# Loads, roundings, waits and the last chunks of a stage, reordered in a one-core encoder layer

## The chip, the cores and the metric

The kernel runs as one program on one core of a Trainium2 chip. The metric is the device time of one execution in microseconds (us). The kernel before takes 1930.33 us, the median of three runs (1929.38 to 1931.54). Besides, one execution was profiled; it took 1929.59 us, and its trace spans 1927.8 us from the first to the last instruction.

## The reference

One layer over 640 tokens (512 of a new stream, 8 x 16 of running streams) with model width 1024, all in fp32:

```python
x = layer_norm(ALPHA * x + 0.5 * swiglu(x, ffn1_w_up, ffn1_w_down), ln1_g, ln1_b)
h, new_buf, S_new = mixer(x, pos, conv_buf, S0, w_in, conv_w, w_conv_br, w_ret_br, w_out)
x = layer_norm(ALPHA * x + h, ln2_g, ln2_b)
x = layer_norm(ALPHA * x + 0.5 * swiglu(x, ffn2_w_up, ffn2_w_down), ln3_g, ln3_b)
```

where `swiglu(x) = (silu(a) * b) @ w_down` with `a, b` the halves of `x @ w_up` (hidden width 2816), and the mixer is a combined projection, a short convolution, a four-head retention and a product with `w_out`. Outputs are the tokens and the new states.

## The kernel before

**Three products for one.** Each fp32 operand is kept as a high part (rounded to fp32r) and a low part (the rest). `mm3` issues three matmuls for each product: low x high, high x low, high x high. So each operand needs a rounding and a subtraction before TensorE (PE) can use it.

**Weights** come in 172 chunks of 512 KB, each loaded twice: as `raw` by the SP queue and, rounded on the way, as `wh` by the POOL queue. GpSimd (POOL) then makes `wl = raw - wh` (`low`, L375). There are three slots; a chunk's loads wait until PE has used the chunk three before (`chunk_used`). `high(n)` issues the `wh` loads up to chunk n; `low` waits for both loads of the next chunk. All of this stands in one hand-written order on each engine, and every engine goes through its list in order.

**Stages.** FFN 1, the mixer's heads, convolution and merge, `w_out`, FFN 2. An FFN begins with a window: four units (a unit is one chunk of 128 columns against all of x, 48 matmuls of 320 columns) give the gate and up halves of two plain tiles of h. In the window VectorE (DVE) works through `x_sums`, two weight sums, `plain_tile(0)`, `x_lo_parts`, two roundings' low parts (A11, S12), `plain_tile(1)`, four more low parts (A12, S3, A22, S4). After that PE does the first down product (`natural`, two halves of the output, one chunk each), and then five groups of four "quads": up products by a Strassen-like scheme that shares sums of weights. POOL's `sums` makes two of these sums from `qraw`; its second waits for DVE's low part of S3 of the quad before. A group ends with `natural` for both halves, its first product issued early by `lead_down`.

**x.** x arrives in eight pieces of 320 KB (`X_PIECES`; 0 to 3 are the first 320 tokens, 4 to 7 the others), loaded by ScalarE's (ACT's) queue while SP and POOL load three chunks and four pieces of `qraw`. DVE rounds and subtracts each piece (`split`, L1303). Then ACT's queue loads z (the residual), 2.5 MB.

**End of a stage.** The last two chunks are split by tokens: PE does token tiles 0 to 2 ("early", `EARLY = 3`) of both chunks first, then tiles 3 and 4 ("late"). DVE's `end_stage` adds the products to z (`down`), takes moments, and makes the layer norm (`scale_and_shift`) of the early tiles while PE is at the late ones; PE transposes z into `ps`, ACT rounds it to `xh`, DVE subtracts to `xl` (`to_T`), and the next stage's first units start on the first 320 tokens (`by_halves`), with the late tiles' transposes between the two halves. Before FFN 2, DVE adds `xh + xl` back into `xin` (L1531).

Line numbers of helpers: L434 is every matmul, L1090 every DVE subtraction, sum or product of two tensors, L1094 the rounding on DVE, L791 every copy on ACT.

Of the kernel before, what the change touches and what calls it, by code (L numbers as in the profile page):

```python
# [10 lines left out]
TT = NT // 128  # L11
# [106 lines left out]
def build_layer(nc, a):  # L118
# [3 lines left out]
    with ctx:  # L122
# [133 lines left out]
        h_ready = sem("h_ready")  # L256
        z_ready = sem("z_ready")
# [61 lines left out]
        def _(sync):  # L319
# [21 lines left out]
            def ffn(k):  # L341
                load(3)
# [20 lines left out]
        def _(pool):  # L363
# [64 lines left out]
        def _(pe):  # L428
# [61 lines left out]
            def natural(n_chunks, l_hi, l_lo, before=None, ends_stage=False, led=None):  # L490
# [15 lines left out]
                for c in range(n_chunks - 2 * ends_stage):  # L506
                    leads = led is not None and c == 0
                    s = led if leads else chunk()
                    if before and not leads:
                        before(c)  # L510
                    for kk in range(2):
                        for t in range(LEAD if leads else 0, TT):
                            product(s, 2 * c + kk, t)
                    owed[0] = True
                if ends_stage:
                    slots = []
                    for tiles in (range(EARLY), range(EARLY, TT)):
                        for n in range(2):
                            c = n_chunks - 2 + n
                            if tiles[0] == 0:  # L520
                                slots.append(chunk())
                                before(c)
# [3 lines left out]
                            owed[0] = tiles[0] > 0  # L526

# [65 lines left out]
            def ffn(first):  # L593
# [5 lines left out]
                for g, tiles in enumerate(GROUPS):  # L599
# [6 lines left out]
                    for half in range(2):  # L606
# [167 lines left out]
            for half in range(2):  # L774
                natural(4, mh, ml, lambda c: pe.wait_ge(conv_ready, KT + 2 * c + 2), ends_stage=half == 1)
# [6 lines left out]
        def _(act):  # L782
# [39 lines left out]

            def window(ffn):

                for j, t in enumerate((0, 2, 1, 3)):
                    act.wait_ge(t_summed, 4 * ffn + j + 1)
                    copy(th[:, t, :], t32[:, t, :]).then_inc(t_hi, 1)
                b = full(2)
                result(nc.scalar.activation(two(sig[:, :]), pair(b), ACT.Sigmoid))
                bk.add(2)  # L830
                for what in range(6):
                    quad_hi_part(QUADS * ffn, what)
                act.wait_ge(psum_free, bk())
                b = full(2)
                result(nc.scalar.activation(two(sig[:, :]), pair(b), ACT.Sigmoid))
                bk.add(2 + 2 * TT)
# [59 lines left out]
            def roots_and_to_T():  # L896
                for tiles in (range(EARLY), range(EARLY, TT)):
                    roots(tiles[0], tiles[-1] + 1)
                    to_T(tiles)

            def to_T(tiles):
                for t in tiles:
                    for q in range(2):
                        b = full()
                        result(copy(xh[:, 4 * q:4 * q + 4, t * 128:(t + 1) * 128],
                                    ps[:, b, :].rearrange("p (a b) -> p a b", a=4)))
# [12 lines left out]
            roots_and_to_T()  # L919
# [129 lines left out]
            roots_and_to_T()  # L1049
# [17 lines left out]
        def _(dve):  # L1067
# [70 lines left out]
            def plain_tile(u):  # L1138
# [8 lines left out]
                split(hh[:, u, :], hl[:, u, :], h32[:, :]).then_inc(h_ready, 1)  # L1147
# [51 lines left out]
            def ffn(k):  # L1199
# [13 lines left out]
                hr.add(2)  # L1213
                down(0.5 / ALPHA, 0)
                down(0.5 / ALPHA, 1)
                for g in range(1, len(GROUPS)):
# [3 lines left out]
                    down(0.5 / ALPHA, 0)  # L1220
                    if g < len(GROUPS) - 1:
                        down(0.5 / ALPHA, 1)
# [47 lines left out]
            def end_stage(k, scale, transpose=True):  # L1270
# [3 lines left out]
                moments(0, range(TT))  # L1274
# [25 lines left out]
            for n, (half, ks) in enumerate(X_PIECES):  # L1300
                c, f = slice(half * HALF, (half + 1) * HALF), slice(ks[0], ks[-1] + 1)
                dve.wait_ge(x_in[n], 16)
# [372 lines left out]
```

## Time and profile before

| | |
|---|---|
| median of three runs | 1930.33 us |
| the profiled execution | 1929.59 us, span 1927.8 us |
| PE busy | 1851.7 us (96%) |
| DVE, POOL, ACT busy | 1121.9, 649.4, 450.1 us |
| mean granted TensorE clock | 0.983 of full |
| chain that ended last | PE 92%, DVE 6%, issue 1%, DMA 1% |

A row of the timeline gives start, duration, engine, line, operation, what it writes and reads, and in brackets the idle time of that engine before it and what ended it. Rows on one engine can overlap a little, since instructions are pipelined. A mean over the span tells little here: the idle time of PE lies in a few places, where stages begin and end, and these are read one by one.

### The profile page before, as it was taken

The page shows a single profiled execution, that of the slowest core. Times are in us where ns is not written, and L with a number is a line of the kernel's source. Part 1 is how long each engine was busy: PE and PEld are TensorE (multiplying, and loading weights), DVE is VectorE, ACT ScalarE, POOL GpSimd, SP SyncE. Part 2 cuts the span into 40 slices and gives each one's busy share as a digit, 9 for nine tenths or more (in the row PEclk, how much of TensorE's full clock was granted, in tenths as well). Part 3 has the DMA queues.
Part 4 walks back from the last instruction along what each step waited for, and adds up shares of the span by engine and source line. Part 5 has one row for each costly group of instructions (what it writes and reads, how often), then busy time and mean ns, then how long its engine had stood idle before and what let it go on. Part 6 is the DMA issues. An engine that isn't in the chain of part 4 may idle for free.

```text
span 1927.8 us, 26735 instructions
## 1 busy us (share of the span) xinstructions
PE 1851.7 (96%) x11200; PEld 1721.4 (89%) x11200; DVE 1121.9 (58%) x1404; ACT 450.1 (23%) x749; POOL 649.4 (34%) x428
## 2 busy tenths in 40 slices
PE   6999999998999999999999999999997899999996
PEld 6899899896889989989989999999986799899895
DVE  6667585567555355355354454334429686585666
ACT  2234243241051051051051000000003134242240
POOL 4333232232333423423423443444433333243230
PEclk9999999998999999999999999999998899999998
DMA  7333323303646646636637544444553323324312
GB/s 275 121 100 112 128 77 132 131 23 110 251 153 217 225 146 229 225 134 242 214 132 252 175 153 143 155 144 149 166 180 132 126 88 112 130 68 140 119 46 98
DMA packets 90328, 286.80 MB, mean 149 GB/s; under 512 B 8928, under 2 KB 11360, under 8 KB 89952
## 3 DMA queue, kind: packets, MB, share of 16 engines
q1 hardware_dynamic: 36288, 132.14, 21.5%
q0 software_dynamic: 24768, 90.19, 13.2%
q10 hardware_dynamic: 29152, 62.76, 8.8%
q8 instruction: 89, 1.46, 0.3%
q14 instruction: 31, 0.25, 0.0%
HBM read 260.86 MB, written 24.19 MB: 148 GB/s over the span
## 4 chain that ended last, share of the span: by engine, by line
PE 92%; DVE 6%; issue 1%; DMA 1%; ACT 0%; ACTq 0%; DVEq 0%
PE ps L434 91%; DVE z L1267 1%; DVE wql L1090 1%; PE ps L651 1%; DMA xin<-in_x_T 1%; DVE xl L1090 1%; DVE z L1264 1%; DVE ct L1090 1%; DVE z L1229 0%; DVE stats L1252 0%; DVE xh L1094 0%; PE ps L620 0%; DVE z L1090 0%; DVE hl L1090 0%; ACT ct L844 0%
## 5 line engine op out<-in xcount | busy, mean ns | idle before, releaser
L381 POOL TENSOR_TENSOR wl<-raw,wh 128x1024 fp32r<-128x1024 f32 x172 | 433.5, 2521 | 82.6 <-DMA wh<-in_weights 78.9
L434 PE MATMUL ps<-xh,wl 128*128 128x320 f32 x1280 | 401.3, 314 | 25.0 <-POOL wl L381 12.8
L434 PE MATMUL ps<-xl,wh 128*128 128x320 f32 x1280 | 399.5, 312 | 0.0
L434 PE MATMUL ps<-xh,wh 128*128 128x320 f32 x1280 | 399.2, 312 | 0.0
L372 POOL DMA_DIRECT2D wh<-in_weights x172 | 96.8, 563 | 876.6 <-PE ps L434 821.6
L434 PEld LDWEIGHTS ps<-xh,wl 128*128 128x128 f32 x1280 | 243.8, 190 | 28.5 <-DVE xl L1090 14.6
L434 PEld LDWEIGHTS ps<-xl,wh 128*128 128x128 f32 x1280 | 244.1, 191 | 0.4
L434 PEld LDWEIGHTS ps<-xh,wh 128*128 128x128 f32 x1280 | 243.8, 190 | 0.0
L434 PE MATMUL ps<-th,wql 128*128 128x320 f32 x640 | 197.7, 309 | 0.0
L434 PE MATMUL ps<-th,wqh 128*128 128x320 f32 x640 | 197.6, 309 | 0.0
L434 PE MATMUL ps<-tl,wqh 128*128 128x320 f32 x640 | 197.4, 308 | 0.0
L1229 DVE SCALAR_TENSOR_TENSOR z<-ps,z 128x512 f32<-128x512 f32 x130 | 88.9, 691 | 176.4 <-PE ps L434 175.8
L434 PE MATMUL ps<-wh,hl 128*128 128x512 f32 x440 | 176.6, 401 | 11.5 <-issue 11.5
L434 PE MATMUL ps<-wh,hh 128*128 128x512 f32 x440 | 175.4, 399 | 0.0
L434 PE MATMUL ps<-wl,hh 128*128 128x512 f32 x440 | 175.3, 398 | 0.0
L1090 DVE TENSOR_TENSOR wql<-qraw,wqh 128x512 fp32r<-128x512 f32 x120 | 159.3, 1327 | 21.7 <-ACT wqh L791 21.7
L791 ACT ACTIVATE pu<-ps 128x320 f32<-128x320 f32 x120 | 52.5, 438 | 417.9 <-PE ps L434 417.9
L434 PE MATMUL ps<-xh,wql 128*128 128x320 f32 x480 | 148.1, 309 | 1.4 <-DVE ct L1090 1.4
L434 PE MATMUL ps<-xl,wqh 128*128 128x320 f32 x480 | 148.0, 308 | 0.0
L434 PE MATMUL ps<-xh,wqh 128*128 128x320 f32 x480 | 148.0, 308 | 0.0
L395 POOL TENSOR_TENSOR quad_s<-qraw 128x512 f32<-128x512 f32 x40 | 53.2, 1330 | 234.7 <-DVE wql L1090 223.6
L1090 DVE TENSOR_TENSOR wql<-quad_s,wqh 128x512 fp32r<-128x512 f32 (+1 forms) x120 | 106.6, 888 | 31.4 <-ACT wqh L791 31.4
(178 smaller groups left out, 3471.5 us busy)
## 6 DMA issues: line engine op xcount, KB each, us to landing
raw<-in_weights SPq DMA_DIRECT2D x172, 512.0 KB, 3.6
wh<-in_weights POOLq DMA_DIRECT2D x172, 512.0 KB, 4.6
qraw<-in_quads SPq DMA_DIRECT2D x80, 512.0 KB, 3.6
state<-in_state_ret ACTq DMA_DIRECT2D x48, 512.0 KB, 7.7
out_ret_sample<-state ACTq DMA_DIRECT2D x32, 512.0 KB, 5.1
xin<-in_x_T ACTq DMA_DIRECT2D x8, 320.0 KB, 16.0
z_scratch<-z ACTq DMA_DIRECT2D x1, 2560.0 KB, 8.8
z<-z_scratch ACTq DMA_DIRECT2D x1, 2560.0 KB, 9.4
```

What stands on the lines that cost most here:

```text
L372: pool.dma_start(wh[:, c % NSPL, :], a["weights"][c]).then_inc(hi_loaded[c % NSPL], 16)
L381: pool.tensor_tensor(wl[:, r, :], raw[:, r, :], wh[:, r, :].bitcast(f32), ALU.subtract).then_inc(chunk_split, 1)
L395: pool.tensor_tensor(qs[:, 0, :], qraw[:, c0, 512:1024], qraw[:, c1, 512:1024], ALU.add).then_inc(pool_sums, 1)
L434: ins = nc.tensor.matmul(out, lhs, rhs, start=start, stop=stop, skip_group_check=adds)
L651: last = nc.tensor.transpose(cols(k, 128, ps[:, b, :]), src, ident[:, :])
L791: return nc.scalar.activation(out, in_, ACT.Copy, **kw)
L1090: return V.tensor_tensor(out, x, y, op)
L1229: V.scalar_tensor_tensor(out=zt, in0=ps[:, b, :], scalar=scale, in1=zt, op0=ALU.mult, op1=ALU.add).then_inc(psum_free, 1)
L1264: step(V.scalar_tensor_tensor(out=z[:, t, :], in0=z[:, t, :], scalar=mv[:, t, 0:1], in1=lng[:, :], op0=ALU.subtract, op1=ALU.mult))
L1267: V.scalar_tensor_tensor(out=z[:, t, :], in0=z[:, t, :], scalar=rt[:, 2, t:t + 1], in1=lnb[:, :], op0=ALU.mult, op1=ALU.add).then_inc(z_re ...
```

## The change

SP and POOL no longer issue all of the first loads at once: the second chunk's loads wait for x pieces 0 to 3, the third's for pieces 4 to 7, and the quads' loads on SP stand behind them. ACT rounds the x pieces, and the two plain tiles of each window, instead of DVE. `natural` waits for one h tile at a time. The last stage of an FFN runs its four chunks in another order (`last_down`; the first half's two chunks used to come first) and splits three of them by tokens; `w_out` splits three instead of two. `end_stage` follows. In the transposes before FFN 2, ACT copies the PSUM bank to `xin` before it rounds it, and DVE's addition L1531 is gone. DVE's wait for z moves from before `ffn(0)` to before the first `down`.

```diff
@@ sync
             def ffn(k):
-                load(3)
+                load(1)
+                if k == 0:
+                    for n in range(len(X_PIECES) // 2):
+                        sync.wait_ge(x_in[n], 16)
+                load(1)
+                if k == 0:
+                    for n in range(len(X_PIECES) // 2, len(X_PIECES)):
+                        sync.wait_ge(x_in[n], 16)
+                load(1)
...
@@ gpsimd
             def ffn(k):
-                high(ck(3))
-                for _ in range(3):
-                    low()
+                high(ck(1))
+                if k == 0:
+                    for n in range(len(X_PIECES) // 2):
+                        pool.wait_ge(x_in[n], 16)
+                high(ck(2))
+                low()
...
+                high(ck(2))
+                low()
+                low()
...
-            for _ in range(H * HEAD_CHUNKS + 7 * KT):
+            for _ in range(H * HEAD_CHUNKS + 7 * KT - 1):
                 high(ck(2))
                 low()
+            low()
             ffn(1)
@@ tensor
-                for c in range(n_chunks - 2 * ends_stage):
+                for c in range(n_chunks - 3 * ends_stage):
                     leads = led is not None and c == 0
                     s = led if leads else chunk()
-                    if before and not leads:
-                        before(c)
                     for kk in range(2):
+                        if before and not leads:
+                            before(2 * c + kk)
...
+            def last_down(led, h0):
+                b0 = bk.at - LEAD
+                def product(s, half, k, t):
+                    at = (t + 3 * half) if t < EARLY else 2 * EARLY + 2 * half + (t - EARLY)
+                    if k == 0 and (half or t >= LEAD):
+                        pe.wait_ge(psum_free, b0 + at - 7)
...
+                for kk in range(2):
+                    for t in range(LEAD, TT):
+                        product(led, 0, kk, t)
+                owed[0] = True
+                parts = [(chunk(), 1, 0)]
+                for tiles in (range(EARLY), range(EARLY, TT)):
+                    for n, (half, k0) in enumerate(((1, 0), (0, 2), (1, 2))):
+                        if tiles[0] == 0 and n:
+                            parts.append((chunk(), half, k0))
+                            pe.wait_ge(h_ready, h0 + 4)
+                        for t in tiles:
+                            for kk in range(2):
+                                product(parts[n][0], half, k0 + kk, t)
+                        owed[0] = tiles[0] > 0
...
-                        natural(tiles // 2, hh, hl, lambda c: pe.wait_ge(h_ready, h0 + 2 * c + 2),
-                                ends_stage=g == len(GROUPS) - 1 and half == 1, led=None if half else led)
+                    if g < len(GROUPS) - 1:
+                        for half in range(2):
+                            natural(tiles // 2, hh, hl, lambda k: pe.wait_ge(h_ready, h0 + k + 1),
+                                    led=None if half else led)
+                    else:
+                        last_down(led, h0)
@@ scalar
+            def plain_hi(n):
+                act.wait_ge(plain_summed, n + 1)
+                result(copy(hh[:, n % 2, :], h32[:, :]))
...
-            def to_T(tiles):
+            def to_T(tiles, keeps):
...
+                        if keeps:
+                            copy(xin[:, part[0], part[1]], x).then_inc(x_kept, 1)
+                        result(copy(xh[:, part[0], part[1]], x))
...
+            for n, (half, ks) in enumerate(X_PIECES):
+                c, f = slice(half * HALF, (half + 1) * HALF), slice(ks[0], ks[-1] + 1)
+                act.wait_ge(x_in[n], 16)
+                result(copy(xh[:, f, c], xin[:, f, c]))
@@ vector
-                split(hh[:, u, :], hl[:, u, :], h32[:, :]).then_inc(h_ready, 1)
+                V.memset(mv[:, TT, 0:1], 0.0).then_inc(plain_summed, 1)
+                act_result()
+                tt(hl[:, u, :], h32[:, :], hh[:, u, :].bitcast(f32), ALU.subtract).then_inc(h_ready, 1)
...
-                moments(0, range(TT))
+                if not after_ffn:
+                    moments(0, range(TT))
+                else:
+                    for t in early:
+                        down(scale, 0, [t])
+                        moments(0, [t])
...
                 scale_and_shift(early[:2])
+                if after_ffn:
+                    down(scale, 0, late)
                 down(scale, 1, late)
                 scale_and_shift(early[2:])
                 if transpose:
                     to_T(early)
+                if after_ffn:
+                    moments(0, late)
                 moments(1, late)
...
-            step(tt(xin[:, :, :], xh[:, :, :].bitcast(f32), xl[:, :, :].bitcast(f32), ALU.add))
-            after()
+            dve.wait_ge(x_kept, 2 * TT)
```

On POOL, at the start of the program, before (`hi_loaded` and `raw_loaded` are the landings of a chunk's two loads, `quad_loaded` those of `qraw`):

```order
L372 DMA wh<-in_weights 128x1024 x3
L381 TENSOR_TENSOR wl<-raw,wh 128x1024 [waits hi_loaded0,raw_loaded0]
L381 TENSOR_TENSOR wl<-raw,wh 128x1024 [waits hi_loaded1,raw_loaded1]
L381 TENSOR_TENSOR wl<-raw,wh 128x1024 [waits hi_loaded2,raw_loaded2]
L395 TENSOR_TENSOR quad_s<-qraw 128x512 [waits quad_loaded1,quad_loaded0]
L399 TENSOR_TENSOR quad_s<-qraw 128x512
```

And now, where `x_in0` to `x_in7` are the landings of the x pieces:

```order
L382 DMA wh<-in_weights 128x1024
L382 DMA wh<-in_weights 128x1024 [waits x_in2,x_in3,x_in1,x_in0]
L391 TENSOR_TENSOR wl<-raw,wh 128x1024 [waits hi_loaded0,raw_loaded0]
L382 DMA wh<-in_weights 128x1024 [waits x_in6,x_in7,x_in5,x_in4]
L391 TENSOR_TENSOR wl<-raw,wh 128x1024 [waits hi_loaded1,raw_loaded1]
L391 TENSOR_TENSOR wl<-raw,wh 128x1024 [waits hi_loaded2,raw_loaded2]
L405 TENSOR_TENSOR quad_s<-qraw 128x512 [waits quad_loaded1,quad_loaded0]
```

Two waits for x now stand in POOL's list ahead of splits that need no x; the quads' sums follow all three splits as before.

On DVE, at the end of FFN 1, before (`psum_full` counts finished banks; `z` is written by `down` at L1229 and by the layer norm at L1264 and L1267):

```order
L1264 SCALAR_TENSOR_TENSOR z<-z,mv,lng 128x1024
L1267 SCALAR_TENSOR_TENSOR z<-z,rt,lnb 128x1024 [waits dve_step]
L1229 SCALAR_TENSOR_TENSOR z<-ps,z 128x512 [waits psum_full] x2
L1264 SCALAR_TENSOR_TENSOR z<-z,mv,lng 128x1024 [waits psum_free]
L1267 SCALAR_TENSOR_TENSOR z<-z,rt,lnb 128x1024 [waits dve_step]
L1090 TENSOR_TENSOR xl<-ps,xh 128x4x128 [waits act_done,psum_full] x6
L1252 BN_STATS stats<-z 128x6 x2
```

And now:

```order
L1336 SCALAR_TENSOR_TENSOR z<-z,mv,lng 128x1024
L1339 SCALAR_TENSOR_TENSOR z<-z,rt,lnb 128x1024 [waits dve_step]
L1301 SCALAR_TENSOR_TENSOR z<-ps,z 128x512 [waits psum_full] x2
L1301 SCALAR_TENSOR_TENSOR z<-ps,z 128x512 [waits psum_full,psum_free]
L1301 SCALAR_TENSOR_TENSOR z<-ps,z 128x512 [waits psum_full]
L1336 SCALAR_TENSOR_TENSOR z<-z,mv,lng 128x1024 [waits psum_free]
L1339 SCALAR_TENSOR_TENSOR z<-z,rt,lnb 128x1024 [waits dve_step]
L1159 TENSOR_TENSOR xl<-ps,xh 128x4x128 [waits act_done,psum_full] x6
L1324 BN_STATS stats<-z 128x6 x4
```

Two evictions of late tiles now stand ahead of the third early tile's norm, and two more moments ahead of the late tiles' norm; before, they were done earlier, while PE was at the last chunks.

## Rows read from the trace of the kernel before

**Rows 1.** Waits of PE, whole span: engine, line, releaser: us, times, longest.

```profile
PE ps L620 <- DVE z L1267: 15.3, 5, 5.9
PE ps L434 <- POOL wl L381: 12.8, 1, 12.8
PE ps L434 <- DVE xl L1090: 12.2, 6, 4.6
PE ps L434 <- issue: 11.5, 2, 7.6
```

**Rows 2.** DMA from 6 to 14 us; q10 is the queue of x.

```profile
DMA packets 1127, 3.18 MB, mean 398 GB/s; under 512 B 97, under 2 KB 466, under 8 KB 1127
...
q10 hardware_dynamic: 386, 0.47, 16.5%
```

**Rows 3.** DMA from 19 to 22 us, when x is all that moves.

```profile
DMA packets 972, 1.18 MB, mean 392 GB/s; under 512 B 56, under 2 KB 971, under 8 KB 972
```

**Rows 4.** Timeline of POOL, 0 to 75 us: start, us, what [idle before].

```profile
55.64 1.66 POOL L399 TENSOR_TENSOR quad_s<-qraw 128x512 f32<-128x512 f32 x1 [2.89 <-DVE wql L1090]
57.24 0.57 POOL L372 DMA_DIRECT2D wh<-in_weights  x1
61.28 2.40 POOL L381 TENSOR_TENSOR wl<-raw,wh 128x1024 fp32r<-128x1024 f32 x1 [3.48 <-DMA wh<-in_weights]
```

**Rows 5.** Timeline of DVE, 34 to 75 us.

```profile
38.64 0.82 DVE L1090 TENSOR_TENSOR sig<-ps,sig 128x640 f32<-128x640 f32 x1
...
41.68 7.90 DVE L1090 TENSOR_TENSOR tl<-t,th 128x1280 fp32r<-128x1280 f32 x4
...
53.53 0.83 DVE L1090 TENSOR_TENSOR hl<-h,hh 128x640 fp32r<-128x640 f32 x1
```

**Rows 6.** Timeline of PE, 54 to 61 us.

```profile
54.45 0.77 PE L434 MATMUL ps<-wh,hl 128*128 128x512 f32 x1 [3.84 <-issue]
...
59.28 0.63 PE L434 MATMUL ps<-wh,hh 128*128 128x512 f32 x1
...
60.01 0.39 PE L434 MATMUL ps<-wl,hh 128*128 128x512 f32 x1
60.24 0.39 PE L434 MATMUL ps<-wh,hh 128*128 128x512 f32 x1
```

**Rows 7.** Timeline of DVE at the end of FFN 1.

```profile
457.57 3.27 DVE L1267 SCALAR_TENSOR_TENSOR z<-z,rt,lnb 128x1024 f32<-128x1024 f32 x1
...
462.07 3.50 DVE L1267 SCALAR_TENSOR_TENSOR z<-z,rt,lnb 128x1024 f32<-128x1024 f32 x1
...
468.13 1.28 DVE L1267 SCALAR_TENSOR_TENSOR z<-z,rt,lnb 128x1024 f32<-128x1024 f32 x1
```

**Rows 8.** Timeline of POOL at the end of FFN 1.

```profile
456.79 2.96 POOL L381 TENSOR_TENSOR wl<-raw,wh 128x1024 fp32r<-128x1024 f32 x1
...
462.13 2.35 POOL L381 TENSOR_TENSOR wl<-raw,wh 128x1024 fp32r<-128x1024 f32 x1
```

**Rows 9.** Timeline of DVE, end of `w_out` and window of FFN 2.

```profile
1447.97 5.73 DVE L1267 SCALAR_TENSOR_TENSOR z<-z,rt,lnb 128x1024 f32<-128x1024 f32 x1
...
1457.04 2.17 DVE L1267 SCALAR_TENSOR_TENSOR z<-z,rt,lnb 128x1024 f32<-128x1024 f32 x1
...
1475.32 5.49 DVE L1090 TENSOR_TENSOR xin<-xh,xl 128x5120 f32<-128x5120 f32 x1
...
1504.99 0.83 DVE L1090 TENSOR_TENSOR hl<-h,hh 128x640 fp32r<-128x640 f32 x1
```

**Rows 10.** Timeline of ACT, late tiles before FFN 2.

```profile
1472.10 2.06 ACT L791 ACTIVATE xh<-ps 128x512 fp32r<-128x512 f32 x4 [7.36 <-PE ps L620]
```

**Rows 11.** Timeline of POOL, window of FFN 2.

```profile
1512.74 2.40 POOL L381 TENSOR_TENSOR wl<-raw,wh 128x1024 fp32r<-128x1024 f32 x1 [3.47 <-DMA wh<-in_weights]
```

**Rows 12.** Timeline of DVE in the tail of the program.

```profile
1912.68 1.28 DVE L1229 SCALAR_TENSOR_TENSOR z<-ps,z 128x512 f32<-128x512 f32 x2
...
1916.53 1.28 DVE L1252 BATCH_NORM_STATS2 stats<-z 128x6 f32<-128x512 f32 x2
```

More of the change, by code:

```diff
@@ L403, in ffn @@
             def ffn(k):
-                high(ck(3))
-                for _ in range(3):
-                    low()
+                high(ck(1))
[4 more added lines that the diff above has]
+                low()
+                if k == 0:
+                    for n in range(len(X_PIECES) // 2, len(X_PIECES)):
+                        pool.wait_ge(x_in[n], 16)
+                high(ck(2))
+                low()
+                low()
                 sums(k)
@@ L517, in natural @@
                     for tiles in (range(EARLY), range(EARLY, TT)):
-                        for n in range(2):
-                            c = n_chunks - 2 + n
+                        for n in range(3):
+                            c = n_chunks - 3 + n
                             if tiles[0] == 0:
                                 slots.append(chunk())
-                                before(c)
+                                before(2 * c + 1)
                             for t in tiles:
@@ L526, in natural @@
                             owed[0] = tiles[0] > 0
+            def last_down(led, h0):
[4 more added lines that the diff above has]
+                        pe.wait_ge(psum_free, b0 + at - 7)
+                    tok, kk = slice(t * 128, (t + 1) * 128), k % 2
+                    last = mm3(ps[:, (b0 + at) % 8, :], (hh[:, k, tok], hl[:, k, tok]),
+                               (cols(kk, 512, wh[:, s, :]), cols(kk, 512, wl[:, s, :])), k == 0, k == 3)
+                    if k == 3:
+                        last.then_inc(psum_full, 1)
+                for kk in range(2):
[12 more added lines that the diff above has]
+                        owed[0] = tiles[0] > 0
+                bk.add(2 * TT - LEAD)
             def lead_down():
@@ L830, in window @@
                 bk.add(2)
-                for what in range(6):
-                    quad_hi_part(QUADS * ffn, what)
+                quad_hi_part(n, A11)
+                quad_hi_part(n, S12)
+                plain_hi(2 * ffn)
+                for what in (A12, S3, A22, S4):
+                    quad_hi_part(n, what)
                 act.wait_ge(psum_free, bk())
@@ L904, in to_T @@
                         b = full()
[L905 to L906 removed]
+                        part = slice(4 * q, 4 * q + 4), slice(t * 128, (t + 1) * 128)
+                        x = four(ps[:, b, :])
+                        if keeps:
+                            copy(xin[:, part[0], part[1]], x).then_inc(x_kept, 1)
+                        result(copy(xh[:, part[0], part[1]], x))
             for n, (half, ks) in enumerate(X_PIECES):
@@ L1219, in ffn @@
                         n += 1
-                    down(0.5 / ALPHA, 0)
                     if g < len(GROUPS) - 1:
+                        down(0.5 / ALPHA, 0)
                         down(0.5 / ALPHA, 1)
@@ L1301, in _ @@
                 c, f = slice(half * HALF, (half + 1) * HALF), slice(ks[0], ks[-1] + 1)
-                dve.wait_ge(x_in[n], 16)
-                split(xh[:, f, c], xl[:, f, c], xin[:, f, c]).then_inc(x_ready, 1)
-            dve.wait_ge(z_in, 32)
+                act_result()
+                tt(xl[:, f, c], xin[:, f, c], xh[:, f, c].bitcast(f32), ALU.subtract).then_inc(x_ready, 1)
             ffn(0)
@@ L1601, in ffn @@
                 t_unit(up, D_FF + f * 128)
-            for half in range(2):
-                natural(down, half * 512, f0, f0 + tiles)
+            if f0 + tiles < FT:
+                for half in range(2):
+                    natural(down, half * 512, f0, f0 + tiles)
+            else:
+                for f in (f0, f0 + 2):
+                    for half in range(2):
+                        natural(down, half * 512, f, f + 2)
             f0 += tiles
```

20 lines of the change are left out of this document (12 added, 8 removed).

## The prediction

> **What bounds the kernel now.** TensorE (PE) is busy for 96% of the span, so the time can only fall where PE stands still. I read the waits of PE first [rows 1]: 15.3 us for DVE's layer norm, 12.8 us for the first weight split, 12.2 us for x, and 11.5 us in two waits that the profile leaves unnamed ("issue"). By their place they belong to five stretches: the start with the window of FFN 1, the end of FFN 1, the end of `w_out`, the window of FFN 2, and the tail, where DVE works alone. Then I read each stretch by itself, since a step saves only what was the last to arrive there.
>
> At the start three queues share the DMA engines: from 6 to 14 us x gets 0.47 MB of 3.18 MB, 0.059 MB per us; alone it gets 1.18 MB in 3 us, 0.39 per us [rows 2, 3]. From 19 to 22 us x still arrives.
>
> In the window, PE's unnamed wait of 3.84 us ends at 54.45 [rows 6], 0.09 us after DVE's `hl` of the second plain tile, which ends at 53.53 + 0.83 = 54.36 [rows 5]. So it is the wait for both h tiles. But another chain stands behind it. POOL's second sum starts at 55.64, released by DVE; only then does POOL issue the next chunk's load (57.24) and split it from 61.28 to 63.68 [rows 4]. This is 9.3 us after the h tile. PE's 30 matmuls of the first down half, twelve at 0.44 us (54.45 to 59.28 are eleven steps) and eighteen at 0.23 [rows 6], end at 63.9: the second half's chunk is ready just as PE needs it, with nothing to spare. FFN 2 has the same: h at 1505.82 [rows 9], split done at 1515.14 [rows 11], again 9.3 us.
>
> **Start and window of FFN 1.** Loads of chunks 1 and 2 now wait for x. What lies ahead of the last x piece is 2.62 MB of x and two chunks of 2 x 0.52 MB, 4.7 MB, by 0.39 some 12 us; begun at 2 us they land at 14, not 22. POOL's list then has two waits and three issues among the splits, but its first split needs only x pieces 0 to 3 (x's 1.31 MB and one chunk: about 8.7 us), an issue of 0.57 and a split of 2.40 [rows 4]: PE starts at about 12, as before (12.8). Its long wait for x, 4.6 [rows 1], goes. None of that is yet time saved, because DVE sets the h tiles. DVE's first gate stood at 38.64 [rows 5], behind work on all of x. x comes 8 us earlier; ACT's rounding takes work off DVE. Against it, z and the quads' pieces now compete, and POOL's sums come after them. I take the gate at 31 (7.6 earlier; bounds 0 and 8). From gate to second h tile it took 15.7 [rows 5]; to this I add 1.0 for two hand-overs to ACT (an estimate; `act_result` waits a few tenths in the rows of roots) and 2.9 for one more POOL split beside DVE's subtractions. That stretching is seen: DVE's pass over two SBUF tensors took 3.27 and 3.50 us where a POOL operation of 2.96 and 2.35 ran, and 1.28 alone [rows 7, 8]. So the second h tile comes 7.6 - 3.9 = 3.7 us earlier, about 50.6, and the second down chunk, if still 9.3 later, at 59.9. PE, which now begins with the first h tile alone, has by then been idle for several microseconds. After such an idle time PE runs at half clock: the granted clock was low from 53.0 to 59.8, and twelve matmuls took 0.44 instead of 0.23 [rows 6], 2.5 us. Before, that slow stretch was hidden, ahead of the chunk; now it lies behind it. Sum: -3.8 + 2.5 = **-1.3**. So I expect the wait per row tile to move PE's wait by one chunk, not to remove it.
>
> **End of FFN 1.** With three chunks split, PE's late part has 36 matmuls instead of 24 at 0.23 [rows 6]: the early tiles are complete 12 x 0.23 = 2.8 us earlier. The two stretched norm passes cost 2.0 and 2.2 over 1.28 [rows 7]; the slots come free later, so POOL's two splits move later against the norm, and both stretches go (-4.2). But one new one comes: the second split then falls on the third tile's pass (+2.1). Two more evictions stand in front of that tile's norm, 1.28 [rows 12], +1.2. The two added moments, 1.28 [rows 12], lie behind the early transposes, where PE has 48 matmuls of another unit: nothing; uncovered they cost 1.3. ACT's part is unchanged. Sum: -2.8 - 4.2 + 2.1 + 1.2 = **-3.7**, between -5.8 and 0 (the third chunk's split must come as early as PE reaches it, and has little spare).
>
> **End of `w_out`.** -2.8 again; the stretch of 5.73 goes [rows 9], -4.45; the third tile's pass at 2.17 stays slow and takes a whole split more, +2.35. ACT now copies each bank twice. Four copies took 2.06 [rows 10], 0.515 each: one delays the last early tile (+0.45) and, for the late tiles, eight instead of four end 2.06 later, of which I count 1.7 since ACT had a little slack. Sum: -2.8 - 4.45 + 2.35 + 0.45 + 1.7 = **-2.8**, between -5.1 and 0.
>
> **Window of FFN 2.** DVE's 5.49 for `xin` goes [rows 9]; but then DVE waits for ACT's first sigmoid and the rounding, about 2.0, and for the two hand-overs, 1.0: the second h tile is 2.2 to 2.5 earlier. The second chunk follows 9.3 later as before, and half clock (+2.5) is now behind it. Sum: **+0.3**, between -2.5 and +2.5.
>
> **Tail.** DVE bounds it without a gap. Early tiles come 2.8 earlier; two evictions and two moments, 0.64 each, move in front [rows 12]: -2.8 + 2.5 = **-0.3**.
>
> **Sum.** -1.3 - 3.7 - 2.8 + 0.3 - 0.3 = -7.8 on the profiled 1929.6 gives 1921.8. The median, 1930.3, is 0.7 above that execution, so **1922.5**.
>
> **The rivals.** *The waits per row tile pay in full.* If the second down chunk isn't late (POOL's second sum not behind DVE), the window of FFN 1 gains 4.6 + 0.8 + 3.84 + 2.5 = 11.7 and that of FFN 2 7.6 + 2.5 = 10.1 [rows 1, 6], 20.8 more than my -1.0: 1902. Against it, POOL's wait for DVE stands in the row at 55.64 [rows 4] and nothing in the new order of POOL frees it. Chance 0.07.
>
> *POOL's splits miss the third early tile's norm.* The two terms of 2.1 and 2.35 fall away: 1918. For it, a landing only has to shift by 2 us. Chance 0.17.
>
> *About the same.* One stage end gives nothing, because the third split chunk is late or ACT's doubled copies stand in front of PE, and the windows lose at half clock: 1927 to 1932. Chance 0.13.
>
> *Slower: x doesn't come faster, and everything waits for it.* POOL and SP now hold the second chunk, the third and the quads until x has landed, while before they flowed anyway. Each microsecond by which the last x piece comes after 14 moves the gate, and so the window, by one. If it lands at 22 as before, the 3.9 that DVE's window became longer and the 2.5 of half clock stand uncovered, +6.4, and the other stages' -6.5 is used up; from 26 the kernel is slower by 0.2%. At the share of 0.059 [rows 2] x would need 44 us; alone it needs 7 [rows 3]. With one chunk in flight beside it I take it nearer to the second. At 30 us the time would be 1938. Chance 0.07. Beside this stands a rule of the Trainium skill, "DMA: Bandwidth & Descriptors", section "Measured (HBM→SBUF, 128 partitions, SWDGE, issued from GpSimd)": loads under 1 MiB don't reach three quarters of the peak. By half of the rate, an estimate from that page's table, the 320 KB pieces would end at about 21 us, and the time would be 1929. The 0.39 MB per us of the x pieces alone [rows 3] speaks against it, since several pieces are under way together.
>
> **How the numbers follow.** My forecast, all five terms as summed, has 0.56, between 1917 and 1926.5. The range of 8 in 10 takes in the rival without collisions, and the quicker part of "about the same": 1913 to 1928. A measurement of this kernel can tell about 0.2%, 3.9 us, from no change. Faster by more than that: 0.56 + 0.07 + 0.17 = 0.80; same 0.13; slower 0.07.
>
> **What the profile after will show.** First x: the last piece near 14 us and no long wait of PE for `xl`; PE's first product near 12. In both windows, a wait for POOL's `wl` in front of the second half's down chunk in place of the wait for both h tiles, followed by a stretch at half clock, and POOL's second sum still released by DVE. At the end of FFN 1, only the third early tile's norm pass stretched, PE's restart after the early transposes some 3.7 us earlier against the last matmul of the stage. Before FFN 2, eight ACT copies of about 0.5 and no `xin` addition. In the tail, no more than half a microsecond. The forecast is wrong if the second down chunk is there when PE reaches it (the first rival), if the last x piece is later than 22 us, or if the third split chunk stands in PE's way at a stage end.

## The result, and the profile after

The changed kernel takes **1917.03 us** (median of four runs, 1916.19 to 1918.13), against 1930.93 for the kernel before in the same rounds: a ratio of 0.9925, 95% interval 0.9913 to 0.9938, or 13.9 us. The forecast was 1922.5, within 1913 to 1928. The direction, the range and most of the mechanism were right; the gain is 6 us larger than the sum said.

The profiled execution of the changed kernel has a span of 1914.4 us, 13.4 less than before. Both kernels issue 11200 matmuls, so the start of the n-th can be set beside the other's; where nothing changes the difference stays put, and its steps are what each stretch gave:

| stretch | forecast | measured |
|---|---|---|
| start and window of FFN 1 | -1.3 | -3.2 |
| end of FFN 1 | -3.7 | -3.4 |
| end of `w_out` | -2.8 | -4.9 |
| window of FFN 2 | +0.3 | -1.2 |
| tail | -0.3 | -0.3 |
| everything between | 0 | -0.4 |
| sum | -7.8 | -13.4 |

A second profiled execution of the same kernel (run `after_same` below, span 1915.5) has 3.0 at the end of `w_out` instead of 4.9; its other steps agree within about 0.5.

The waits of PE (first the wait, then total, times, longest) show the exchange against [rows 1]:

```profile
PE ps L454 <- POOL wl L391: 25.1, 4, 12.7
PE ps L673 <- DVE z L1339: 10.0, 3, 5.5
PE ps L454 <- DVE xl L1159: 8.6, 4, 2.5
...
PE ps L454 <- DVE hl L1159: 2.0, 2, 1.3
```

The two unnamed waits (11.5) are gone, and the wait for POOL's weight split has grown by 12.3. DVE's norm costs 5.3 less, x 3.6 less.

**x.** The page's DMA issues give the median from issue to landing of the eight pieces; before:

```profile
xin<-in_x_T ACTq DMA_DIRECT2D x8, 320.0 KB, 16.0
```

and after:

```profile
xin<-in_x_T ACTq DMA_DIRECT2D x8, 320.0 KB, 6.8
```

POOL's third load, which waits for the last piece, is issued at 12.92, so all of x was there by then. PE's first product started at 12.65, about as before (12.77).

**The window of FFN 1**, DVE's timeline (start, duration, engine, line, what, idle before), to be held against [rows 5]:

```profile
29.85 0.82 DVE L1159 TENSOR_TENSOR sig<-ps,sig 128x640 f32<-128x640 f32 x1
...
41.64 3.43 DVE L1159 TENSOR_TENSOR wql<-quad_s,wqh 128x1024 fp32r<-128x1024 f32 x1
...
47.65 0.82 DVE L1159 TENSOR_TENSOR hl<-h,hh 128x640 fp32r<-128x640 f32 x1 [0.80 <-ACT hh L844]
```

POOL's timeline there, against [rows 4]:

```profile
41.10 2.89 POOL L391 TENSOR_TENSOR wl<-raw,wh 128x1024 fp32r<-128x1024 f32 x1 [3.62 <-DMA wh<-in_weights]
45.24 1.29 POOL L405 TENSOR_TENSOR quad_s<-qraw 128x512 f32<-128x512 f32 x1 [1.25 <-DVE wql L1159]
49.76 1.68 POOL L409 TENSOR_TENSOR quad_s<-qraw 128x512 f32<-128x512 f32 x1 [3.23 <-DVE wql L1159]
51.38 0.57 POOL L382 DMA_DIRECT2D wh<-in_weights  x1
55.50 2.33 POOL L391 TENSOR_TENSOR wl<-raw,wh 128x1024 fp32r<-128x1024 f32 x1 [3.54 <-DMA wh<-in_weights]
```

And PE's, against [rows 6]:

```profile
48.53 0.50 PE L454 MATMUL ps<-wh,hl 128*128 128x512 f32 x1 [0.71 <-DVE hl L1159]
...
51.89 0.40 PE L454 MATMUL ps<-wh,hh 128*128 128x512 f32 x1
57.88 0.80 PE L454 MATMUL ps<-wh,hl 128*128 128x512 f32 x1 [5.59 <-POOL wl L391]
58.48 0.63 PE L454 MATMUL ps<-wl,hh 128*128 128x512 f32 x1
```

The gate moved from 38.64 to 29.85 and the second h tile from 54.36 to 48.47. The second pair's second sum is still released by DVE, and its chain ends at 57.83, 9.36 us after the h tile as before (9.32). PE has finished the first half at 52.3 and waits 5.59 us, and the products after that are slow. By the same matmul PE is 6.1 us ahead when the second half begins and 3.2 ahead when the slow stretch is over.

**The end of FFN 1 and of `w_out`.** DVE's last passes of the third early tile, first at the end of FFN 1, then at the end of `w_out`, to be read beside [rows 7, 9]:

```profile
459.24 3.24 DVE L1339 SCALAR_TENSOR_TENSOR z<-z,rt,lnb 128x1024 f32<-128x1024 f32 x1
...
1438.46 1.28 DVE L1339 SCALAR_TENSOR_TENSOR z<-z,rt,lnb 128x1024 f32<-128x1024 f32 x1
...
1440.98 2.11 DVE L1336 SCALAR_TENSOR_TENSOR z<-z,mv,lng 128x1024 f32<-128x1024 f32 x1
1443.12 1.28 DVE L1339 SCALAR_TENSOR_TENSOR z<-z,rt,lnb 128x1024 f32<-128x1024 f32 x1
...
1450.80 2.33 DVE L1159 TENSOR_TENSOR rt<-rt 128x2 f32<-128x2 f32 x1
1453.15 2.27 DVE L1336 SCALAR_TENSOR_TENSOR z<-z,mv,lng 128x1024 f32<-128x1024 f32 x1
```

POOL's splits there:

```profile
458.13 3.27 POOL L391 TENSOR_TENSOR wl<-raw,wh 128x1024 fp32r<-128x1024 f32 x1
...
1439.64 2.36 POOL L391 TENSOR_TENSOR wl<-raw,wh 128x1024 fp32r<-128x1024 f32 x1 [1.72 <-DMA wh<-in_weights]
...
1443.25 3.39 POOL L391 TENSOR_TENSOR wl<-raw,wh 128x1024 fp32r<-128x1024 f32 x1 [0.71 <-DMA wh<-in_weights]
1450.74 2.36 POOL L391 TENSOR_TENSOR wl<-raw,wh 128x1024 fp32r<-128x1024 f32 x1 [4.11 <-DMA wh<-in_weights]
```

At the end of FFN 1 the stretched pass is the forecast's, 3.24 beside a split of 3.27. At the end of `w_out` the split fell a little earlier, on the pass before. The third tile's last pass began 0.13 us ahead of the next split and ran in 1.28; here the split took longer, 3.39. A later split then stretched the late tiles' work, down to an operation on 128x2 numbers. In the second execution the last pass began 0.6 us behind that split, and was stretched:

```profile
1441.86 3.25 DVE L1339 SCALAR_TENSOR_TENSOR z<-z,rt,lnb 128x1024 f32<-128x1024 f32 x1
```

**The window of FFN 2 and the tail.** DVE starts the gate at 1473.06 after 2.09 of idle time for ACT's sigmoid, as forecast (about 2.0); POOL's chunk follows the second h tile, which ends at 1491.33, by 9.25 us:

```profile
1473.06 0.82 DVE L1159 TENSOR_TENSOR sig<-ps,sig 128x640 f32<-128x640 f32 x1 [2.09 <-ACT sig L887]
...
1490.50 0.83 DVE L1159 TENSOR_TENSOR hl<-h,hh 128x640 fp32r<-128x640 f32 x1 [0.80 <-ACT hh L844]
...
1896.81 2.60 DVE L1301 SCALAR_TENSOR_TENSOR z<-ps,z 128x512 f32<-128x512 f32 x4
...
1901.96 2.47 DVE L1324 BATCH_NORM_STATS2 stats<-z 128x6 f32<-128x512 f32 x4
```

In the tail four evictions and four moments stand where there were two and two [rows 12]; they eat what the earlier tiles give.

### The profile page after: what moved, and what is told of

It is laid out like the page before. It is cut to its first block and busy times, and to the rows that moved or that the text cites. A ratio compares the mean times of both kernels' runs of the same rounds, so it can differ in the third digit from the quotient of the medians.

```text
span 1914.4 us, 26761 instructions
## 1 busy us (share of the span) xinstructions
PE 1847.2 (96%) x11200; PEld 1718.6 (90%) x11200; DVE 1109.4 (58%) x1395; ACT 463.7 (24%) x771; POOL 650.9 (34%) x428
## 5 line engine op out<-in xcount | busy, mean ns | idle before, releaser
L1159 DVE TENSOR_TENSOR wql<-quad_s,wqh 128x512 fp32r<-128x512 f32 (+1 forms) x120 | 110.9, 924 | 31.8 <-ACT wqh L844 31.8
```

The source lines that it names most:

```text
L1159: return V.tensor_tensor(out, x, y, op)
```

## The experiments

Times are medians; the kernel before took 1931.15, 1932.04 and 1931.99 us in the rounds of the three groups of runs. The changed kernel ran again in the second group:

> The changed kernel as it is, on the chip of the runs beside it, to have it in the same rounds as the others. Expected within 0.1% of its first time, 1915 to 1919.

It took 1917.29 us (1916.64 to 1918.78), ratio 0.9924 (0.9912 to 0.9936).

### Does the wait per row tile save anything?

```diff
-  natural(tiles // 2, hh, hl, lambda k: pe.wait_ge(h_ready, h0 + k + 1),
+  natural(tiles // 2, hh, hl, lambda k: pe.wait_ge(h_ready, h0 + 2 * (k // 2) + 2),
```

> The changed kernel with one part undone: the down products wait for both h tiles of a pair again. Theory (the second down chunk sets the end of both windows, and the slow clock that follows PE's idle time now lies behind it): PE waits until the second h tile, 48.5 and 1491.3 in the trace of the changed kernel, and its 30 products of the first half, twelve of them slow, take 9.4 us, to 57.9 and 1500.7. The second chunk is split at 57.8 and 1500.6, as in the changed kernel, and the second half runs at full clock: 2.9 and 1.7 us less, so the kernel is about 4 us faster than the changed one, near 1913. Rival (the wait per tile saves what it removes): 4.4 us later in the first window and 5 in the second, near 1926. A third: no difference, if the slow stretch has the same length wherever the idle time stands, 1917.

1914.83 us (1911.86 to 1914.88), ratio 0.9910 (0.9895 to 0.9925): not slower, but by the intervals not clearly faster either. In the trace the second window gave 1.3 of the expected 1.7. The first gave 1.2 of 2.9; the fourth unit's weight split came late there. So I ran it beside the changed kernel:

> The changed kernel with the wait for both h tiles of a pair, a second time, beside the changed kernel itself. In the first run of it the second window was 1.3 us shorter, as expected; in the first window a late weight split in front of the fourth unit took 1.6 of the gain away. Theory (the wait per tile saves nothing while the second down chunk is late): 1 to 4 us faster than the changed kernel in the same rounds. Rival: slower by 3 us or more. If the fourth unit's split is late by chance, a run without that shows a first window 2.8 us shorter.

1914.73 us (1913.84 to 1916.62) beside 1917.29: 2.6 us **faster** without the part that was meant to let PE start earlier. The ranges only just miss each other (1916.62 and 1916.64) and the intervals of the ratios overlap, so the traces must carry it: by the same matmul the two windows are 1.9 and 2.8 us shorter than in the changed kernel's execution of these rounds. PE in the window of FFN 1:

```profile
48.78 0.76 PE L454 MATMUL ps<-wh,hl 128*128 128x512 f32 x1 [4.26 <-issue]
...
51.05 0.63 PE L454 MATMUL ps<-wh,hh 128*128 128x512 f32 x1
...
52.38 0.40 PE L454 MATMUL ps<-wh,hl 128*128 128x512 f32 x1
...
58.30 0.50 PE L454 MATMUL ps<-wh,hl 128*128 128x512 f32 x1 [0.87 <-POOL wl L391]
58.64 0.39 PE L454 MATMUL ps<-wl,hh 128*128 128x512 f32 x1
```

PE waits 4.26 us for the h tiles, its first products are slow, and it reaches the second chunk almost when this is ready; behind it all runs at full clock. The chunk sets the end of the stretch in both kernels, but here the slow products stand in front of it, where there is time, and in the changed kernel behind it.

### Why the second chunk is late

The chunk's load is moved ahead of POOL's second pair of sums, first with its split, then alone:

```diff
@@ early_split, in gpsimd ffn
                 sums(k)
                 low()
+                high(ck(2))
                 low()
-                sums(k)
                 low()
+                sums(k)
```

> The changed kernel with the second down chunk of each window loaded and split before POOL's second pair of weight sums, instead of behind it. Theory (PE's 5.5 us in each window come from POOL's list, where the load stands behind a sum that waits for DVE): the wait for wl in front of the second half goes; the split now runs beside DVE's work on the second h tile and may delay that by up to 2.4, so PE's wait in each window falls from 6.3 and 6.8 to about 3, and the half clock is shorter: 6 to 12 us less, 1905 to 1911. Rival (DVE's low parts of the weights set the window's end as well): the wait moves in front of the first quad, and the time stays over 1914.

1906.65 us (1905.75 to 1907.71), ratio 0.9871 (0.9857 to 0.9886). The first window is 6.7 us shorter than the changed kernel's, the second 5.3. POOL's and DVE's rows in the first:

```profile
42.45 5.12 POOL L391 TENSOR_TENSOR wl<-raw,wh 128x1024 fp32r<-128x1024 f32 x2 [2.72 <-DMA wh<-in_weights]
47.53 1.29 POOL L405 TENSOR_TENSOR quad_s<-qraw 128x512 f32<-128x512 f32 x1
```

```profile
42.84 0.81 DVE L1160 TENSOR_TENSOR sig<-ps,sig 128x640 f32<-128x640 f32 x1
47.46 0.82 DVE L1160 TENSOR_TENSOR h<-ps,sig 128x640 f32<-128x640 f32 x1 [3.81 <-PE ps L455]
```

Both splits are over at 47.57. DVE now waits for PE, and PE goes from the fourth unit into the down products without a gap and at full clock. A table of PE by stretches (length, busy time and matmuls, granted clock, DMA share, GB/s), the changed kernel:

```profile
50.00:56.00 6.00, 2.29 (x10) 1.00 0.33 87
56.00:62.00 6.00, 4.12 (x10) 0.60 0.51 156
```

and early_split:

```profile
50.00:56.00 6.00, 6.00 (x28) 1.00 0.36 100
56.00:62.00 6.00, 6.00 (x30) 1.00 1.01 326
```

Twenty products against 58 in the same twelve microseconds. So the chain in POOL's list, and not DVE's h tile, bounded the window.

```diff
@@ early_high, in gpsimd ffn
                 low()
                 low()
+                high(ck(1))
                 sums(k)
                 low()
```

> The changed kernel with only the load of the second down chunk moved ahead of POOL's second pair of sums; its split stays behind them. Theory (the 9.3 us from the second h tile to that split are DVE's third low part, POOL's sum, the issue 0.57, the landing 3.5 and the split 2.4; the load alone is 4.1 of them): the split runs at 51.4 to 53.8 and 1494.3 to 1496.7, PE waits 1.5 instead of 5.5 us in each window, no split falls on the second h tile: 8 us less, and up to 4 more if the clock doesn't fall after so short a wait: 1905 to 1909. Rival (the load lands late wherever it is issued, since the queues are full): no change, over 1914.

1908.73 us (1908.02 to 1909.87), ratio 0.9879 (0.9864 to 0.9893). PE in the first window:

```profile
48.79 0.50 PE L455 MATMUL ps<-wh,hl 128*128 128x512 f32 x1 [0.69 <-DVE hl L1160]
54.50 0.63 PE L455 MATMUL ps<-wh,hl 128*128 128x512 f32 x1 [1.96 <-POOL wl L391]
```

The wait fell from 5.59 to 1.96, not 1.5: the split took 2.79 beside DVE's last sum. A slow stretch of 3.4 us followed all the same. The load's place alone is worth some 8 us. The split's place seems worth 2 more, which the intervals do not separate; by the traces the two windows of early_split are 3.4 shorter together.

With the chunk early, the wait per tile can be tested for what it was meant to do:

> The kernel with the early second chunk (early_split, 1906.65), but with the wait for both h tiles of a pair. Theory (the wait per tile is worth something once the second chunk is no longer late, since PE then has 15 products of 3.5 us to do while DVE makes the second tile): PE stands still until the second tile's low part, 50.1 and 1488.6 instead of starting at 47.0 and 1485.9, and half clock comes with it: 3 to 5 us longer in the first window and 1 to 4 in the second, so 4 to 9 us slower than early_split, 1911 to 1916. Rival (nothing, as in the changed kernel): within 2 us, 1905 to 1909.

1915.92 us (1915.21 to 1916.78), ratio 0.9916 (0.9902 to 0.9930): 9.3 us slower than early_split, at the upper end of what I expected.

```profile
50.91 0.77 PE L455 MATMUL ps<-wh,hl 128*128 128x512 f32 x1 [6.41 <-issue]
```

PE stood 6.41 us in the first window and 4.64 in the second, and the slow stretch came with both. The same edit costs 2.6 us with a late chunk and saves 9.3 with an early one.

In early_split PE still stands 3.13 us in front of the fourth unit:

```diff
                 low()
                 low()
+                if k == 0:
+                    high(ck(1))
                 sums(k)
```

> early_split, and in the first window the fourth chunk's load is issued ahead of POOL's first weight sums instead of behind them (28.7 in the trace of early_split; the slot is free since about 21). Theory (in early_split PE's 3.1 us in front of the fourth unit are the wait for this split, whose load landed at 35.0): the load is issued at about 25 and landed by 31, the split ends near 33.5 instead of 38.4, PE's wait and the 3.4 us at half clock behind it go; then the second h tile bounds the window: 2 to 5 us less, 1902 to 1905. Rival (the queues are full of z and the quads' pieces, and the load lands at 35 whenever it is issued): no change, 1906 to 1907.

1906.96 us (1905.97 to 1907.83), ratio 0.9869 (0.9856 to 0.9883): nothing. POOL's row of the fourth split:

```profile
33.83 3.61 POOL L391 TENSOR_TENSOR wl<-raw,wh 128x1024 fp32r<-128x1024 f32 x1 [4.70 <-DMA raw<-in_weights]
```

The load, issued 3.4 us earlier, landed only 1.2 earlier, and the last to land is now `raw`; the DMA engines were busy without a break from 24 to 33 us. PE's wait did fall from 3.13 to 1.42, but the splits then met DVE's low parts, and the second h tile came 1.1 later. What was gained at one place went at the next.

### The three split chunks

```diff
-                for c in range(n_chunks - 3 * ends_stage):
+                for c in range(n_chunks - 2 * ends_stage):
...
-                    else:
-                        last_down(led, h0)
...
-                if after_ffn:
-                    down(scale, 0, late)
```

> The changed kernel with two chunks instead of three split by tokens at the ends of FFN 1, w_out and FFN 2, in the old order of the last chunks, with the old order of evictions. Theory (the three split chunks give the gains at the two stage ends): 3.4 us come back at the end of FFN 1, some 5 at the end of w_out, less what ACT's second copies cost there, 0.3 in the tail: 1923 to 1926. Rival (the gain at the end of w_out comes from a POOL split that no longer falls on a norm pass, by other loads' times): only FFN 1's end loses, 1919 to 1921.

1926.33 us (1924.66 to 1927.11), ratio 0.9971 (0.9961 to 0.9982). By the same matmul 3.2 us come back at the end of FFN 1 and 5.8 at the end of `w_out`, 0.3 in the tail. DVE at the end of `w_out`:

```profile
1441.19 3.27 DVE L1305 SCALAR_TENSOR_TENSOR z<-z,rt,lnb 128x1024 f32<-128x1024 f32 x1
...
1445.69 3.50 DVE L1305 SCALAR_TENSOR_TENSOR z<-z,rt,lnb 128x1024 f32<-128x1024 f32 x1
```

The stretched passes of the first two tiles are back, in the same sizes as at the end of FFN 1 before [rows 7]. So the edit works in two ways: the early tiles are complete sooner, and POOL's splits no longer meet the first two norms. The rival fell. The run takes back the third split chunk and the new order of the last chunks together; which of the two does more is not shown.

### What moved the first gate

```diff
@@ loads_at_once, sync and gpsimd
-                load(1)
-                if k == 0:
-                    for n in range(len(X_PIECES) // 2):
-                        sync.wait_ge(x_in[n], 16)
...
+                load(3)
...
-                high(ck(2))
+                high(ck(3))
                 low()
...
```

> The changed kernel with the old first loads: three chunks at once on SP and POOL, the quads' pieces right behind, nothing waits for x. ACT still rounds x. Theory (x lands at 14 instead of 22 because the other queues hold back, and the first gate stands behind x): x lands near 22 again, the first gate goes from 29.9 to between 33 and 38, and the time is 3 to 8 us longer, 1920 to 1925. Rival (the gain in this window comes from ACT's rounding and x is not what counts): within 1 us, 1916 to 1918.

1922.68 us (1922.17 to 1923.69), ratio 0.9954 (0.9938 to 0.9971). The first subtraction of x and the gate, on DVE:

```profile
15.25 10.31 DVE L1143 TENSOR_TENSOR xl<-xin,xh 128x640 fp32r<-128x640 f32 x8 [15.25 <-ACT xh L828]
...
34.72 0.83 DVE L1143 TENSOR_TENSOR sig<-ps,sig 128x640 f32<-128x640 f32 x1 [2.09 <-ACT sig L871]
```

The gate is 4.9 us later than in the changed kernel, and the window 4.3 longer. PE's first product comes at 16.22 here: ACT stood in the issue of the last two pieces until 13.16 and rounded the first piece only then.

The end of `w_out` is 2.9 us longer than in the changed kernel's first execution and 1.0 longer than in its second. The edit acts there too, since POOL goes through the same list in FFN 2: the old order issues three loads ahead of the first split, the new one puts the first split ahead of the third issue. With the old order two splits run back to back on the third early tile's norm, POOL first, then DVE:

```profile
1444.79 4.66 POOL L383 TENSOR_TENSOR wl<-raw,wh 128x1024 fp32r<-128x1024 f32 x2
```

```profile
1445.15 5.38 DVE L1320 SCALAR_TENSOR_TENSOR z<-z,mv,lng 128x1024 f32<-128x1024 f32 x1
```

So the order of the loads works at a second place, by way of the splits.

```diff
@@ x_on_dve, scalar
-                act.wait_ge(x_in[n], 16)
-                result(copy(xh[:, f, c], xin[:, f, c]))
+                pass
...
@@ x_on_dve, vector
-                act_result()
-                tt(xl[:, f, c], xin[:, f, c], xh[:, f, c].bitcast(f32), ALU.subtract).then_inc(x_ready, 1)
+                dve.wait_ge(x_in[n], 16)
+                split(xh[:, f, c], xl[:, f, c], xin[:, f, c]).then_inc(x_ready, 1)
```

> The changed kernel with the rounding of the x pieces back on DVE, beside its subtractions; the order of the first loads stays. Theory (DVE is busy without a gap from the first piece to the weight sums, so eight more roundings of about 0.5 lie on its way to the first gate): the first gate is 3 to 4 us later, and the window with it, 1920 to 1921. Rival (DVE waits for POOL's first weight sums anyway, 1.2 us): 1 to 2.5 us of it hidden, 1918 to 1919.5.

1919.33 us (1918.86 to 1922.40), ratio 0.9938 (0.9921 to 0.9954). The gate is at 33.16, 3.3 later, and the window is 2.7 longer: by the trace nearer to the theory, though the time falls in the rival's range. The two parts together, 4.9 and 3.3, are nearly the whole 8.8 by which the gate moved. DVE's wait for z, 1.06 us ahead of the sums in the kernel before, is gone as well; no run tests it by itself.

### The copies in front of FFN 2

```diff
-            roots_and_to_T(True)
+            roots_and_to_T(False)
...
-            dve.wait_ge(x_kept, 2 * TT)
+            step(tt(xin[:, :, :], xh[:, :, :].bitcast(f32), xl[:, :, :].bitcast(f32), ALU.add))
+            after()
```

> The changed kernel without ACT's copies of the banks into xin, and with DVE's addition of xh and xl back in front of FFN 2. Theory (the addition stood on DVE's way to the first gate of the window, but the copies cost ACT some 2 us in front of the units, and DVE waits 2.1 for ACT's first sigmoid without it): the second h tile comes 2.5 to 3.5 later, the early transposes 0.5 and the late ones 1 to 2 earlier: 1 to 3 us slower than the changed kernel, 1918 to 1920. Rival (the whole 5.5 counts): 1922 or more.

1918.87 us (1917.79 to 1919.50), ratio 0.9930 (0.9915 to 0.9945). Without the copies the end of `w_out` is 1.5 us shorter and the window 4.7 longer, 3.2 in all by the trace; the timed difference, 1.6 to 1.8, is inside the intervals. That is against the changed kernel's first execution. In the second one the third tile's last pass is stretched as it is here (3.24), and against it the end of `w_out` is 3.4 shorter and the window 4.3 longer. Taking the addition off DVE was worth most of its 5.5; what ACT's copies cost, 1.5 to 3.4, is less than that.

### A faster version

```diff
@@ es_plain: early_split, and in the windows, scalar
-                plain_hi(2 * ffn)
...
-                plain_hi(2 * ffn + 1)
@@ vector
-                V.memset(mv[:, TT, 0:1], 0.0).then_inc(plain_summed, 1)
-                act_result()
-                tt(hl[:, u, :], h32[:, :], hh[:, u, :].bitcast(f32), ALU.subtract).then_inc(h_ready, 1)
+                split(hh[:, u, :], hl[:, u, :], h32[:, :]).then_inc(h_ready, 1)
```

> early_split, with the rounding of the two plain tiles of each window back on DVE (0.49 a rounding in the trace of the kernel before, instead of 0.9 for the way over ACT). Theory (in early_split the second window is bound by DVE's way to the second h tile): 0.4 less for each of its tiles, some 0.8 in the second window and 0 to 0.8 in the first, which the fourth unit bounds: 1905 to 1906.5. Rival (DVE's rounding, too, waits for POOL's splits, and the added work on DVE costs more than the way over ACT): 1907 to 1909.

1904.08 us (1903.01 to 1905.83), ratio 0.9855 (0.9840 to 0.9870). The windows are 0.8 and 1.2 shorter than in early_split. In the first this is not shown to be the edit's: PE waits 2.43 us in front of the fourth unit instead of 3.13, and its granted clock stays at 1.0 behind it, where early_split had 0.5 from 39.45 to 42.87. DVE in the first:

```profile
31.79 0.49 DVE L1162 CAST hh<-h 128x640 fp32r<-128x640 f32 x1
...
46.50 1.32 DVE L1162 CAST hh<-h 128x640 fp32r<-128x640 f32 x1
```

One rounding runs in 0.49; the other waits for POOL's split and takes 1.32, as the rival said, but this doesn't use up the gain. It is the fastest of the kernels here, 27.9 us under the kernel before. The intervals do not separate it from early_split; 1.3 of the 2.9 us between the two traces lie at the end of `w_out`, which this edit doesn't touch.

## Why the prediction was right, and where its sum was short

**The windows: mechanism right, three sizes off.** The step "the wait per row tile moves PE's wait by one chunk, not away" held in both windows: 9.36 and 9.25 us from the second h tile to the chunk, as in the kernel before. That the slow clock then lies behind the chunk was right too: 2.9 us in the first window (forecast 2.5) and 1.7 in the second (2.5). The term that was mis-sized is DVE's way to the second h tile. The gate came at 29.85, not 31. From there I had added 1.0 for the hand-overs to ACT and 2.9 for one more split. They cost 0.7 (an idle time of 0.81 instead of a rounding) and 2.2 (3.43 against 1.21 for the same pass). In sum the tile came 2.1 earlier than forecast. In the second window it came 2.8 earlier than before, where I had 2.2 to 2.5. The experiments carry the cause: with the load and its split moved the whole wait goes, and with the pairwise wait back the time falls.

**x.** All of x was there by 12.92, where I had estimated 14, and the first product at 12.65 where I had 12. The share of the queues was the reason, since the old loads alone put the gate back by 4.9. The rule of the Trainium skill, "DMA: Bandwidth & Descriptors", section "Measured (HBM→SBUF, 128 partitions, SWDGE, issued from GpSimd)", that transfers of 1 MiB and more are needed for three quarters of the peak, and my estimate of 21 us from its table do not fit here: from 8 to 12 us x's queue moved 1.50 of 1.59 MB, 0.375 MB per us, in pieces of 320 KB behind each other. That table was taken on GpSimd's queue, and x came on ACT's.

**The end of FFN 1**: -3.4 against -3.7, with the one stretched pass where it was put (3.24). Here all steps held.

**The end of `w_out`**: the step that failed is "takes a whole split more, +2.35". In the first profiled execution the third tile's last pass began just ahead of the split and ran in 1.28, so 2.35 and the old stretch of 0.9 both fell away; the rival in which POOL misses this norm came true in this execution. At PE's restart on the first tokens this shows as 8.1 us gained. In the second execution the pass took 3.25, 1.1 over the 2.17 of before, and the restart gained 5.7. Of the eleven traces with three split chunks and the new loads, eight have this pass at 3.24 or 3.25 and three at 1.28: how a split falls against a norm changes between runs of the same kernel, and here a few tenths of a us decide it. I could have given this term only as a range. With the old order of the loads the third tile's two passes take 2.4 more than before (`loads_at_once`: 5.38 and 1.28 against 2.06 and 2.17), which is the size I had; my sum left out that the new order also holds for FFN 2's first loads. The late tiles then took 3.1 back (2.7 in the second execution): I had 2.15 for ACT's copies, which the run without them puts at 1.5 to 3.4, and nothing for the split at 1450.74 that stretched their norm.

**The tail** was as forecast. Of the rivals, the one with full pay in the windows did not occur. It is what early_split makes of the kernel: its windows gain 9.8 and 6.4 us over the kernel before, where I had put 11.7 and 10.1 on that rival.

So of the 5.6 us that the first trace gains beyond the sum, 3.4 come from the windows' sizes. 2.1 come from the end of `w_out` and are luck: in the second execution 0.2 of them are left.

## What to carry to other kernels

When a wait is made finer, follow the other things that the next step needs: if one of them is late by its own chain, the wait only moves, and it can even cost, if the engine's slow stretch then stands behind the late thing instead of in front. Look in the issuing engine's list for a load that stands behind work for which it doesn't wait; moving the issue alone gave some 8 of the 10 us. And two transfers that share the queues are not equally urgent: the order of the first loads moved x by more than 9 us at no cost to the first product. A list that two stages share carries an edit to both: the order of the first loads also moved POOL's splits at the end of `w_out`.

## What the runs showed of the hardware

The length of PE's last wait alone does not tell whether a slow stretch (granted clock 0.5) follows. After 1.96 us in early_high it did (0.63 for the next product); after 0.71 in the changed kernel (0.50, then 0.39) and after 2.43 and 2.29 in es_plain's windows it did not. After 6.41 twelve products were slow, as after the 3.84 of before. Its cost depends on where it falls more than on the wait: with a late chunk, 2.9 us behind the chunk and nothing in front of it.

DVE operations that read two SBUF tensors and begin while a POOL sum or split runs wait for it; in the changed kernel's trace all 109 of these end no earlier than POOL's. Even the smallest does: a product of 128x2 numbers took 2.33 us beside a split of 2.36, against 0.16 for the same line elsewhere. Where DVE's pass began first, by 0.13 us, it ran in its usual 1.28 and POOL's split took 3.39 instead of 2.36. A rounding from SBUF to SBUF waits as well (1.32 against 0.49). The subtractions that read PSUM were not stopped: at the end of `w_out` six of them took 3.69 beside a split, at the end of FFN 1 3.66 without one.
